# A decoder layer's setup: the modulation product with four weight groups loaded at once and multiplied in 32-column strips

## The chip, the cores and the metric

The kernel runs on one core of one Trainium2 chip, in one launch. The metric is the device time of an execution in microseconds (us). Before the change the median of three runs is 3274.16 us (3268.97 to 3295.19).

## What is computed

One layer of a hybrid decoder over 2048 tokens of 1024 channels, all in float32. A conditioning vector `c` of 1024 numbers gives six rows of 1024 numbers, the modulation, with which the layer's two halves are shifted, scaled and gated. Cut to what matters here:

```python
c_act = jax.nn.silu(c)
mod = (c_act @ w_mod[l] + b_mod[l])[:, None, :]          # (1, 1024) @ (1024, 6144)
sh1, sc1, g1, sh2, sc2, g2 = jnp.split(mod, 6, axis=-1)
u = x * (1.0 + sc1) + sh1
mix = _token_mixers(u, w_in[l], w_out[l], ...)           # projection u @ w_in, four mixers, @ w_out
x = _layer_norm(ALPHA * x + (1.0 + g1) * mix, ln1_g[l], ln1_b[l])
u = x * (1.0 + sc2) + sh2
ffn = _moe_ffn(u, w_router[l], e_bias[l], w13[l], w2[l], ws13[l], ws2[l])
x = _layer_norm(ALPHA * x + (1.0 + g2) * ffn, ln2_g[l], ln2_b[l])
```

The first two rows, `sh1` and `sc1`, are needed before anything else can start; the other four are needed later.

## The kernel before

The program has four stages, each a block in which the five engines run their own instruction streams, joined by semaphores: the setup (lines 226 to 397), the token mixers (four passes of 512 tokens), the experts, and the last layer norm. Between the setup and the mixers stands a barrier of all engines (L397): no engine begins the mixers before each has ended its part of the setup, and the queues of SyncE and ScalarE count with it.

The modulation is cut into twelve column groups of 512 (`j` from 0 to 11); a group's weights are a tile of 128 partitions by 8 rows by 512 columns. Groups 0 to 3 (`EARLY = 4`) make `sh1` and `sc1` and belong to the setup, groups 4 to 11 are spread over the first pass of the mixers.

- **GpSimd** (L245 to L284) fills constants: `ones`, the identity `ident`, masks, the selector `sel4` (1.0 in the partitions 0, 32, 64 and 96, else 0), and last, under the mark "list", a pattern with which the experts' lists are initialised.
- **SyncE** (L287 to L308) issues transfers in program order: `c`; the four weight groups into two buffers of the arena, `wm[0]` and `wm[1]`, so that group 2 waits for product 0 and group 3 for product 1; the first 512 tokens (`ut`, over the same memory as `wm[0]`) after product 2; the first of seven weight groups of the input projection (`wb[0]`, over `wm[1]`) after product 3; the weights of the groups 4 and 5 into `wm_late`, two buffers in the memory that `wout` takes later; two stores of the list pattern, and two stores of zeros. It then waits until tokens and projection weights have landed.
- **ScalarE** (L310 to L348) takes silu of `c` and makes `crep`, eight tiles of 128 by 128 in which each column repeats `c`. It issues the bias rows (`brow`, one transfer for each of the two rows) and the channel parameters (`cv`), computes two small functions, waits for product 1 and issues the 17 late loads (L332).
- **TensorE** (L350 to L364): for each early group eight products of 128 columns by 512 into one PSUM bank (L357), so that each of the 128 partitions gets the whole row. In float32 each product stands in the trace as two instructions. Then `cols`: for each of the two rows, eight products with a row of one partition as weights (L363) turn the row of 1024 into 128 partitions by 8 columns.
- **VectorE** (L366 to L396) works on some parameters, adds the bias to each group (L389), adds 1.0 to the second row (L393), and copies the columns to `shcol` and `sccol`.

Behind the barrier VectorE applies `sccol` and `shcol` to the tokens (L1015), TensorE projects them (L537: 21 tiles of 8 products, three tiles to each group of projection weights), and SyncE issues the next projection groups (L453) and weight groups (L457). The groups 4 to 11 are multiplied between the projection's tiles (L554) in the form that the setup gets now: `crep` with 32 columns only, the eight rows shared out over four strips of 32 partitions of the output, and a product with `sel4` (L543) that adds the strips.

Of the kernel before, what the change touches and what calls it, by code (L numbers as in the profile page):

```python
# [24 lines left out]
P = 128  # L25
D = 1024
# [65 lines left out]
def build(nc, t):  # L92
# [129 lines left out]
    def flat(a):  # L222
        return a[:, :, :].rearrange("p a b -> p (a b)")
# [16 lines left out]
    LATE = 17  # L240
    wm_late = [flat(wout)[:, h * DC * 512:(h + 1) * DC * 512].rearrange("p (c n) -> p c n", c=DC) for h in range(2)]
    w_mod = t["w_mod"].rearrange("(p c) n -> p c n", c=DC)
    listpat = kr[0:NE + 1, :, :, :, :].rearrange("p a b c d -> p (a b c d)").bitcast(I32)
    with nc.Block() as block:
        @block.gpsimd  # L245
        def _(pool):
            do = stepper(pool, PO)
            for a, v in ((ones, 1.0), (ident, 0.0), (maskf, 1.0), (levm, 0.0), (blk1, 0.0), (scan_keep, 1.0), (wri, 0.0),
                         (hid, 0.0), (xb, 0.0), (pd, 0.0), (pc, 0.0), (hlast, 0.0), (state, 0.0), (cum_sel, 0.0), (eye2, 0.0)):
                do(pool.memset(a[tuple([slice(None)] * len(a.shape))], v), ("set", a.name), wait=False)  # L250
            do(pool.memset(sel4, 0.0))
            for q in range(4):
                do(pool.memset(sel4[32 * q:32 * q + 1, :], 1.0))
            for j, v in enumerate((LN_EPS, 1e-12, GN_EPS, 1.0)):
                do(pool.memset(epsc[:, j:j + 1], v), ("eps", j))
            do(pool.affine_select(out=ident[:, :], in_=ident[:, :], compare_op=ALU.not_equal, fill=1.0, base=0,
                                  pattern=[[-1, P]], channel_multiplier=1))
# [28 lines left out]
        @block.sync  # L286
        def _(sp):  # L287
            sp.dma_start(small[:, 0:DC], t["c"].rearrange("a (p c) -> p (a c)", c=DC)).then_inc(XL.sem, 16)
            for j in range(EARLY):
                if j >= 2:  # L290
                    need(sp, PE, ("mod", j - 2))
                c = (WE, WO)[j % 2]
                sp.dma_start(wm[j % 2], w_mod[:, :, j * 512:(j + 1) * 512]).then_inc(c.sem, c.mark(j, 16))
            need(sp, PE, ("mod", EARLY - 2))
            sp.dma_start(ut, t["xt"][:, :, 0:TB]).then_inc(SL.sem, 16)
            need(sp, PE, ("mod", EARLY - 1))
            sp.dma_start(wb[0], t["w_in"][:, 0]).then_inc(SL.sem, 16)
            for j in range(EARLY, EARLY + 2):
                sp.dma_start(wm_late[j % 2], w_mod[:, :, j * 512:(j + 1) * 512]).then_inc(mod_loaded[j % 2], 16)
            need(sp, PO, "list")  # L300
            lv = LISTS.rearrange("(e h n) c -> e h (n c)", h=2, n=CAP // 2)
            for h in range(2):
                sp.dma_start(lv[:, h, :], listpat).then_inc(first_stored, 16)
            z = flat(hid)[:, 0:D]
            sp.dma_start(U2[SEQ:SEQ + P, :], z).then_inc(first_stored, 16)
            sp.dma_start(YACC[SEQ:SEQ + P, :], z).then_inc(first_stored, 16)
            sp.wait_ge(SL.sem, 32)
            sp.drain()  # L308

        @block.scalar  # L310
        def _(act):
            do = stepper(act, AC)

            act.wait_ge(XL.sem, 16)
# [5 lines left out]
            for r in range(2):  # L320
                act.dma_start(brow[r], t["b_mod"][0, r * D:(r + 1) * D].partition_broadcast(P)).then_inc(R0.sem, 16)
            act.dma_start(cv[:, :], t["chan"]).then_inc(R1.sem, 16)
# [11 lines left out]
            need(act, PE, ("mod", 1))  # L334
# [15 lines left out]
        @block.tensor  # L350
        def _(pe):
            need(pe, AC, ("crep", DC - 1))
            for j in range(EARLY):
                c = (WE, WO)[j % 2]
                need(pe, c, j)
                for k in range(DC):
                    mm = pe.matmul(bank[j % 4][:, :], crep[:, k, :], wm[j % 2][:, k, :], start=(k == 0), stop=(k == DC - 1))  # L357
                mm.then_inc(PE.sem, PE.mark(("mod", j)))
            for r in range(2):
                need(pe, DV, ("row", r))  # L360
                v = rows[r][0:1, :].rearrange("p (n c) -> p n c", c=DC)
                for k in range(DC):
                    mm = pe.matmul(bank[5][:, r * DC + k:r * DC + k + 1], v[:, :, k], ones[0:1, 0:1], start=True, stop=True)  # L363
            mm.then_inc(PE.sem, PE.mark("cols"))  # L364

        @block.vector  # L366
        def _(dve):
# [16 lines left out]
            do(dve.tensor_scalar(chalf[:, :], acc, 4.0, None, ALU.mult))  # L384
            dve.wait_ge(R0.sem, 2 * 16)
            for j in range(EARLY):
                r, o = j // 2, (j % 2) * 512
                need(dve, PE, ("mod", j))
                do(dve.tensor_tensor(rows[r][:, o:o + 512], bank[j % 4][:, :], brow[r][:, o:o + 512], ALU.add), ("mod", j))  # L389
                if j == 1:  # L390
                    dve.sem_inc(DV.sem, DV.mark(("row", 0)))
                if j == 3:
                    do(dve.tensor_scalar(rows[r], rows[r], 1.0, None, ALU.add), ("row", r))  # L393
            need(dve, PE, "cols")
            do(dve.tensor_copy(shcol[:, :], bank[5][:, 0:DC]))
            do(dve.tensor_copy(sccol[:, :], bank[5][:, DC:2 * DC]))  # L396
# [1783 lines left out]
```

## Time and profile before

| | |
|---|---|
| Median of three runs | 3274.16 us (3268.97 to 3295.19) |
| The profiled execution | 3276.66 us, its span 3274.9 us |
| Granted clock of TensorE over the span, mean | 0.964 of 2.4 GHz |
| Bytes moved in the span | 537.92 MB, mean 164 GB/s |
| First 330 us | TensorE busy 284.1 us, transfers at 150 GB/s |
| Last stage, from 3195 us | TensorE busy 0.0 us, VectorE 64.5 of 80 us |

PE is TensorE's products, PEld its weight loads (they overlap), DVE is VectorE, ACT ScalarE, POOL GpSimd, SP SyncE; SPq and ACTq are the instruction queues that issue transfers, and a duration there is that of the issue, not of the transfer. `arena`, `wout`, `factors` are names of memory: `arena` holds `wm`, `crep`, `ut` and `wb` in turn, `wout` holds `wm_late`, `factors` holds the first two rows. "Idle before" is how long an engine stood before an instruction, with what released it. PEclk is the granted clock of TensorE as a share of 2.4 GHz: 1.00 and 0.50 are its two levels, a value between them a mean. "Landing" is the time from a transfer's issue to its semaphore.

### The profile page before, as it was taken

The numbers are of one execution on the slowest core, as the hardware profiler recorded it, in microseconds if no ns is written. First come the engines' busy times: TensorE is split into PE (matmuls) and PEld (weight loads), VectorE is DVE, ScalarE is ACT, GpSimd is POOL, SyncE is SP. The second block draws the span as 40 slices with busy tenths as digits, with TensorE's granted clock in tenths as the row PEclk, the third lists the DMA queues.
The fourth block names the chain that finished last, engine by engine and source line by source line (L and its number), as shares of the span: only waits on it lengthen the run. The fifth ranks groups of instructions, "written<-read, shape, count | busy, mean of one in ns | idle before, by whom it ended". The sixth has DMA issues, their size and how long they took to land. (4 is left out here: it accounts for less than half of the span.)

```text
span 3274.9 us, 60231 instructions
## 1 busy us (share of the span) xinstructions
PE 2987.0 (91%) x17292; PEld 2145.6 (66%) x17293; DVE 2061.8 (63%) x3375; ACT 1051.0 (32%) x1718; POOL 1054.3 (32%) x1352
## 2 busy tenths in 40 slices
PE   7988999899989998968799999999999999999980
PEld 3436554655475447546688888888777888888770
DVE  1284778677867686655466675667666666565647
ACT  0122222222222223221244353445444444444421
POOL 2002031203020302015344444454455444444543
PEclk8989999999999999978899999999999999999995
DMA  8421221032103210143777788778888788788865
GB/s 303 178 80 46 110 97 58 2 116 91 58 2 116 106 42 2 62 151 67 212 226 230 218 267 233 230 225 279 253 255 245 234 238 247 204 248 226 258 139 218
DMA packets 113791, 537.92 MB, mean 164 GB/s; under 512 B 15572, under 2 KB 15700, under 8 KB 93066
## 3 DMA queue, kind: packets, MB, share of 16 engines
q1 hardware_dynamic: 55420, 342.92, 27.9%
q0 software_dynamic: 55888, 188.58, 24.9%
q10 hardware_dynamic: 2368, 4.81, 0.4%
q8 instruction: 81, 1.33, 0.2%
q14 instruction: 34, 0.28, 0.0%
HBM read 408.19 MB, written 128.07 MB: 164 GB/s over the span
## 5 line engine op out<-in xcount | busy, mean ns | idle before, releaser
L537 PE MATMUL bank<-arena 128*128 128x512 f32 x1344 | 592.5, 598 | 8.5 <-DVE arena L1015 8.5
L1561 PE MATMUL bank<-w_high,xt_high 128*128 (+1 forms) x1416 | 568.8, 402 | 32.1 <-DVE xt_low L1763 31.2
L1561 PE MATMUL bank<-w_high,xt_low 128*128 (+1 forms) x1416 | 556.7, 393 | 0.0
L1561 PE MATMUL bank<-w_low,xt_high 128*128 (+1 forms) x1416 | 554.9, 392 | 0.0
L537 PEld LDWEIGHTS bank<-arena 128*128 128x128 f32 x1344 | 254.1, 192 | 327.1 <-issue 314.6
L1801 DVE SCALAR_TENSOR_TENSOR yo<-bank,list_w,g2p 128x512 f32<-128x512 f32 x320 | 225.4, 746 | 262.6 <-PE bank L1579 134.3
L1744 DVE TENSOR_TENSOR w_low<-raw,w_high (+1 forms) x260 | 306.1, 1221 | 101.1 <-ACT w_high L1665 99.9
L1986 POOL DMA_INDIRECT y_acc<-yo,sidx x176 | 311.4, 1769 | 82.2 <-POOL sidx L1984 82.2
L1579 PE MATMUL bank<-w_high,ht_high 128*128 (+1 forms) x704 | 295.4, 420 | 42.9 <-issue 23.5
L1561 PEld LDWEIGHTS bank<-w_high,xt_high 128*128 128x128 f32 x1416 | 268.4, 190 | 88.7 <-issue 37.1
L1665 ACT ACTIVATE w_high<-raw (+1 forms) x260 | 260.2, 1052 | 151.0 <-issue 134.6
L1561 PEld LDWEIGHTS bank<-w_high,xt_low 128*128 128x128 f32 x1416 | 266.6, 188 | 57.0
L1561 PEld LDWEIGHTS bank<-w_low,xt_high 128*128 128x128 f32 x1416 | 267.4, 189 | 52.0
L1579 PE MATMUL bank<-w_high,ht_low 128*128 (+1 forms) x704 | 282.1, 401 | 0.0
L1579 PE MATMUL bank<-w_low,ht_high 128*128 (+1 forms) x704 | 280.3, 398 | 0.0
L1955 POOL COPY sidx<-list_tok 128x1 int32 x160 | 50.6, 316 | 583.7 <-DMA y_acc<-yo,sidx 580.4
L1702 ACT ACTIVATE hm<-bank 128x256 f32<-128x256 f32 x177 | 67.8, 383 | 514.6 <-PE bank L1561 514.6
L1763 DVE TENSOR_TENSOR xt_low<-bank,xt_high 128x512 fp32r<-128x512 f32 x326 | 209.8, 685 | 32.6 <-ACT xt_high L1683 31.1
L1779 DVE TENSOR_TENSOR hm<-hm,bank 128x256 f32<-128x256 f32 x177 | 73.9, 418 | 227.0 <-ACT hm L1702 226.2
L1961 POOL DMA_INDIRECT xg<-u_rows,gidx x167 | 193.4, 1158 | 69.6 <-POOL gidx L1959 66.1
L1540 PEld LDWEIGHTS bank<-ident,xg 128*128 128x128 f32 x1304 | 171.6, 192 | 21.9 <-DMA xg<-u_rows,gidx 8.8
L1683 ACT ACTIVATE xt_high<-bank 128x512 fp32r<-128x512 f32 x326 | 177.2, 595 | 18.7 <-PE bank L1540 9.3
(454 smaller groups left out, 4568.6 us busy)
## 6 DMA issues: line engine op xcount, KB each, us to landing
raw<-in_w SPq DMA_DIRECT2D x65, 2048.0 KB, 10.7
raw<-in_w SPq DMA_DIRECT2D x65, 1024.0 KB, 6.7
arena<-in_w_in SPq DMA_DIRECT2D x28, 1536.0 KB, 7.7
wout<-in_w_mod SPq DMA_DIRECT2D x8, 2048.0 KB, 9.3
arena<-in_w_mod SPq DMA_DIRECT2D x4, 2048.0 KB, 11.0
arena<-in_xt SPq DMA_DIRECT2D x4, 2048.0 KB, 11.5
factors<-in_x SPq DMA_DIRECT2D x16, 512.0 KB, 12.1
u_rows<-tmp SPq DMA_DIRECT2D x16, 512.0 KB, 2.6
```

Of the source, the lines that this page charges most:

```text
L537: mm = pe.matmul(bank[n % 4][:, :], wb[g % 2][:, c, (n % GRP) * P:(n % GRP + 1) * P], ut[:, c, :], start=(c == 0), stop=(c == DC - 1))
L1540: mm = pe.transpose(bank[k // 4][:, (k % 4) * P:(k % 4 + 1) * P], v[:, :, k], ident[:, :])
L1561: mm = pe.matmul(bank[2 + q][:, :], xt_p[q][xp][:, k, :], w13p[wp][:, bass.ds(par * DC + k, 1), :].rearrange("p a n -> p (a n)"), start=(k ...
L1579: mm = pe.matmul(bank[5 + h][:, :], ht_p[q][xp][:, k * P:(k + 1) * P], w2p[wp][:, bass.ds(par * 2 + k, 1), h * 512:(h + 1) * 512].rearrang ...
L1665: act.activation(w13p[0][:, bass.ds(par * DC + k * w, w), :].rearrange("p a n -> p (a n)"), raw13[:, bass.ds(par, 1), k * w * 512:(k + 1) ...
L1683: act.activation(xt_p[q][0][:, 4 * h:4 * h + 4, :].rearrange("p a b -> p (a b)"), bank[h][:, :], ACT.Copy).then_inc(xt_high, 1)
L1744: low = dve.tensor_tensor(w13p[1][:, at, :].rearrange("p a n -> p (a n)"), raw13[:, bass.ds(par, 1), k * w * 512:(k + 1) * w * 512].rearra ...
L1763: dve.tensor_tensor(xt_p[q][1][:, 4 * h:4 * h + 4, :].rearrange("p a b -> p (a b)"), turned, xt_p[q][0][:, 4 * h:4 * h + 4, :].rearrange(" ...
L1779: dve.tensor_tensor(hm[q][:, :], hm[q][:, :], bank[2 + q][:, DE:2 * DE], ALU.mult).then_inc(hm_ready, 1)
L1801: dve.scalar_tensor_tensor(out=yo[1 - q][:, c], in0=bank[5 + half][:, :], scalar=scale, in1=g2p1[:, c], op0=ALU.mult, op1=ALU.mult).then_i ...
L1961: pool.indirect_dma_start(out=xg[q][:, :], out_offset=None, in_=U2[:, :], in_offset=bass.IndirectOffsetOnAxis(ap=gidx[q][:, 0:1], axis=0)) ...
L1986: pool.indirect_dma_start(out=YACC[:, :], out_offset=bass.IndirectOffsetOnAxis(ap=sidx[q][:, 0:1], axis=0), in_=yo[q][:, :], in_offset=Non ...
```

## The change

Groups 2 and 3 get buffers of their own (the two of `wm_late`), so that all four early groups are issued one after the other. Each group is multiplied in four strips of 32 output partitions, two products for each strip. The sum of the strips is left in the rows: VectorE adds the bias in one partition only (`ident[:, 0:1]` is 1.0 in partition 0 and 0 elsewhere), and the products that make the columns take the whole 128 partitions of the row as weights and a column of `sel4` as the other operand, which adds the four strips. The columns of the first row are made after product 2, into bank 4, those of the second after product 3, into bank 5; 1.0 is added to the eight columns. Around it, waits and order move: GpSimd makes `ident` and `sel4` first, ScalarE issues its three early transfers ahead of its first wait, SyncE loads the tokens after product 0, the first projection group after product 1, and the groups 4 and 5 (into the same memory as the groups 2 and 3) after the products 2 and 3; the 17 late loads wait for product 3 instead of 1.

```diff
@@ GpSimd: order
-            for a, v in ((ones, 1.0), (ident, 0.0), (maskf, 1.0), (levm, 0.0), (blk1, 0.0), (scan_keep, 1.0), (wri, 0.0),
+            for a, v in ((ones, 1.0), (ident, 0.0)):
+                do(pool.memset(a[tuple([slice(None)] * len(a.shape))], v), ("set", a.name))
+            do(pool.affine_select(out=ident[:, :], in_=ident[:, :], compare_op=ALU.not_equal, fill=1.0, base=0,
+                                  pattern=[[-1, P]], channel_multiplier=1), "ident")
+            do(pool.memset(sel4, 0.0))
+            for q in range(4):
+                do(pool.memset(sel4[32 * q:32 * q + 1, :], 1.0), "sel4")
+            for a, v in ((maskf, 1.0), (levm, 0.0), (blk1, 0.0), (scan_keep, 1.0), (wri, 0.0),
...
@@ SyncE
+    EARLY_LOADED = (WE, WO, X0, X1S)
+    early = [*wm, *wm_late]
             for j in range(EARLY):
-                if j >= 2:
-                    need(sp, PE, ("mod", j - 2))
-                c = (WE, WO)[j % 2]
-                sp.dma_start(wm[j % 2], w_mod[:, :, j * 512:(j + 1) * 512]).then_inc(c.sem, c.mark(j, 16))
-            need(sp, PE, ("mod", EARLY - 2))
+                sp.dma_start(early[j], w_mod[:, :, j * 512:(j + 1) * 512]).then_inc(EARLY_LOADED[j].sem, 16)
+            need(sp, PE, ("mod", 0))
             sp.dma_start(ut, t["xt"][:, :, 0:TB]).then_inc(SL.sem, 16)
-            need(sp, PE, ("mod", EARLY - 1))
+            need(sp, PE, ("mod", 1))
             sp.dma_start(wb[0], t["w_in"][:, 0]).then_inc(SL.sem, 16)
             for j in range(EARLY, EARLY + 2):
+                need(sp, PE, ("mod", j - 2))
                 sp.dma_start(wm_late[j % 2], w_mod[:, :, j * 512:(j + 1) * 512]).then_inc(mod_loaded[j % 2], 16)
@@ ScalarE
+            act.dma_start(cv[:, :], t["chan"]).then_inc(R1.sem, 16)
+            for r in range(2):
+                act.dma_start(brow[r], t["b_mod"][0, r * D:(r + 1) * D].partition_broadcast(P)).then_inc(R0.sem, 16)
             act.wait_ge(XL.sem, 16)
...
-            for r in range(2):
-                act.dma_start(brow[r], t["b_mod"][0, r * D:(r + 1) * D].partition_broadcast(P)).then_inc(R0.sem, 16)
-            act.dma_start(cv[:, :], t["chan"]).then_inc(R1.sem, 16)
...
-            need(act, PE, ("mod", 1))
+            need(act, PE, ("mod", EARLY - 1))
             load(lora[:, :], t["lora"])
@@ TensorE
+            def columns(r):
+                need(pe, DV, ("mod", 2 * r + 1))
+                v = rows[r].rearrange("p (n c) -> p n c", c=DC)
+                for k in range(DC):
+                    mm = pe.matmul(bank[4 + r][:, k:k + 1], v[:, :, k], sel4[:, 0:1], start=True, stop=True)
+                mm.then_inc(PE.sem, PE.mark(("cols", r)))
+
+            need(pe, PO, "sel4")
             for j in range(EARLY):
-                c = (WE, WO)[j % 2]
-                need(pe, c, j)
-                for k in range(DC):
-                    mm = pe.matmul(bank[j % 4][:, :], crep[:, k, :], wm[j % 2][:, k, :], start=(k == 0), stop=(k == DC - 1))
+                pe.wait_ge(EARLY_LOADED[j].sem, 16)
+                for i in range(2):
+                    for q in range(4):
+                        mm = pe.matmul(bank[j][32 * q:32 * q + 32, :], crep[:, 2 * q + i, 0:32], early[j][:, 2 * q + i, :],
+                                       start=(i == 0), stop=(i == 1))
                 mm.then_inc(PE.sem, PE.mark(("mod", j)))
-            for r in range(2):
-                need(pe, DV, ("row", r))
-                v = rows[r][0:1, :].rearrange("p (n c) -> p n c", c=DC)
-                for k in range(DC):
-                    mm = pe.matmul(bank[5][:, r * DC + k:r * DC + k + 1], v[:, :, k], ones[0:1, 0:1], start=True, stop=True)
-            mm.then_inc(PE.sem, PE.mark("cols"))
+                if j == 2:
+                    columns(0)
+            columns(1)
@@ VectorE
+            need(dve, PO, "ident")
             dve.wait_ge(R0.sem, 2 * 16)
             for j in range(EARLY):
                 r, o = j // 2, (j % 2) * 512
                 need(dve, PE, ("mod", j))
-                do(dve.tensor_tensor(rows[r][:, o:o + 512], bank[j % 4][:, :], brow[r][:, o:o + 512], ALU.add), ("mod", j))
-                if j == 1:
-                    dve.sem_inc(DV.sem, DV.mark(("row", 0)))
-                if j == 3:
-                    do(dve.tensor_scalar(rows[r], rows[r], 1.0, None, ALU.add), ("row", r))
-            need(dve, PE, "cols")
-            do(dve.tensor_copy(shcol[:, :], bank[5][:, 0:DC]))
-            do(dve.tensor_copy(sccol[:, :], bank[5][:, DC:2 * DC]))
+
+                do(dve.scalar_tensor_tensor(out=rows[r][:, o:o + 512], in0=brow[r][:, o:o + 512], scalar=ident[:, 0:1],
+                                            in1=bank[j][:, :], op0=ALU.mult, op1=ALU.add), ("mod", j), wait=False)
+            need(dve, PE, ("cols", 0))
+            do(dve.tensor_copy(shcol[:, :], bank[4][:, 0:DC]))
+            need(dve, PE, ("cols", 1))
+            do(dve.tensor_scalar(sccol[:, :], bank[5][:, 0:DC], 1.0, None, ALU.add))
```

## Rows read from the trace of the kernel before

**Rows 1.** The page: busy time by engine, and two groups of part 5.

```profile
PE 2987.0 (91%) x17292; PEld 2145.6 (66%) x17293; DVE 2061.8 (63%) x3375; ACT 1051.0 (32%) x1718; POOL 1054.3 (32%) x1352
...
L537 PEld LDWEIGHTS bank<-arena 128*128 128x128 f32 x1344 | 254.1, 192 | 327.1 <-issue 314.6
...
L1801 DVE SCALAR_TENSOR_TENSOR yo<-bank,list_w,g2p 128x512 f32<-128x512 f32 x320 | 225.4, 746 | 262.6 <-PE bank L1579 134.3
```

**Rows 2.** Stages: length, busy PE, PEld, DVE, ACT, POOL, then clock, DMA share, GB/s.

```profile
0.00:13.50 13.50, 0.00 (x0) 0.01 (x1) 0.02 (x1) 3.95 (x11) 11.80 (x35) 1.00 0.82 279
...
13.50:17.50 4.00, 3.93 (x5) 1.85 (x6) 1.41 (x9) 1.69 (x3) 3.08 (x15) 1.00 0.99 370
...
17.50:23.00 5.50, 5.50 (x13) 2.32 (x12) 3.27 (x19) 0.00 (x0) 4.25 (x20) 1.00 0.03 13
...
32.00:35.50 3.50, 3.50 (x5) 1.42 (x6) 0.00 (x0) 0.00 (x0) 0.00 (x0) 0.51 1.03 327
...
52.00:57.00 5.00, 3.29 (x14) 3.20 (x14) 0.33 (x2) 0.00 (x0) 0.00 (x0) 0.56 1.04 422
...
57.00:63.20 6.20, 0.00 (x0) 0.00 (x0) 0.00 (x0) 0.00 (x0) 0.00 (x0) 0.50 1.03 382
```

**Rows 3.** Timeline of TensorE: start, duration (us), line, count, [idle before <-releaser].

```profile
13.57 16.38 PE L357 MATMUL bank<-arena 128*128 128x512 f32 x32 [13.57 <-DMA arena<-in_w_mod]
31.90 15.70 PE L357 MATMUL bank<-arena 128*128 128x512 f32 x32 [1.95 <-DMA arena<-in_w_mod]
47.52 7.76 PE L363 MATMUL bank<-ones,factors 1*128 1x1 f32 x32
63.81 23.73 PE L537 MATMUL bank<-arena 128*128 128x512 f32 x48 [8.53 <-DVE arena L1015]
87.48 1.92 PE L554 MATMUL bank<-wout,arena 128*32 128x512 f32 x16
```

**Rows 4.** Timeline of SyncE's queue at the setup's end; durations are the issues' own.

```profile
48.02 1.27 SPq L299 DMA_DIRECT2D wout<-in_w_mod  x2
...
49.34 11.63 SPq L303 DMA_DIRECT2D expert_lists<-factors  x1
...
61.80 0.42 SPq L306 DMA_DIRECT2D y_acc<-hid  x1
...
63.16 0.33 SPq L453 DMA_DIRECT2D arena<-in_w_in  x1
```

**Rows 5.** Single lines: loads of L293 (first two), L299 (first), L453 (first).

```profile
L293 SPq DMA_DIRECT2D arena<-in_w_mod x2: 651/664/677, 1.2 to 2.0; - x2
...
DMA to landing us min/median/max: 12.2/14.5/16.8
...
L299 SPq DMA_DIRECT2D wout<-in_w_mod x1: 544/544/544, 48.0 to 48.0; - x1
...
DMA to landing us min/median/max: 16.4/16.4/16.4
...
L453 SPq DMA_DIRECT2D arena<-in_w_in x1: 333/333/333, 63.2 to 63.2; - x1
...
DMA to landing us min/median/max: 17.1/17.1/17.1
```

**Rows 6.** Timeline of ScalarE, its queue: last replicas, first and last late load.

```profile
4.14 0.97 ACT L318 ACTIVATE arena<-ones,small 128x128 f32<-128x128 f32 x3
...
30.04 0.34 ACTq L332 DMA_DIRECT2D lora<-in_lora  x1
...
40.65 0.66 ACTq L332 DMA_DIRECT2D ebias<-in_e_bias  x1
```

**Rows 7.** Timeline of VectorE: the setup's last copy, first instructions behind the barrier.

```profile
55.59 0.17 DVE L396 COPY sccol<-bank 128x8 f32<-128x8 f32 x1
63.21 1.00 DVE L1015 TENSOR_SCALAR arena<-arena,sccol,shcol 128x512 f32<-128x512 f32 x2 [7.46 <-PEq L397]
```

**Rows 8.** Timeline of GpSimd: its last instruction of the setup.

```profile
26.78 1.04 POOL L284 IOTA factors<- 65x1024 int32 x1
```

More of the change, by code:

```diff
@@ L247, in _ @@
             do = stepper(pool, PO)
-            for a, v in ((ones, 1.0), (ident, 0.0), (maskf, 1.0), (levm, 0.0), (blk1, 0.0), (scan_keep, 1.0), (wri, 0.0),
+            for a, v in ((ones, 1.0), (ident, 0.0)):
[6 more added lines that the diff above has]
+            for a, v in ((maskf, 1.0), (levm, 0.0), (blk1, 0.0), (scan_keep, 1.0), (wri, 0.0),
                          (hid, 0.0), (xb, 0.0), (pd, 0.0), (pc, 0.0), (hlast, 0.0), (state, 0.0), (cum_sel, 0.0), (eye2, 0.0)):
                 do(pool.memset(a[tuple([slice(None)] * len(a.shape))], v), ("set", a.name), wait=False)
-            do(pool.memset(sel4, 0.0))
-            for q in range(4):
-                do(pool.memset(sel4[32 * q:32 * q + 1, :], 1.0))
             for j, v in enumerate((LN_EPS, 1e-12, GN_EPS, 1.0)):
                 do(pool.memset(epsc[:, j:j + 1], v), ("eps", j))
-            do(pool.affine_select(out=ident[:, :], in_=ident[:, :], compare_op=ALU.not_equal, fill=1.0, base=0,
-                                  pattern=[[-1, P]], channel_multiplier=1))
             for j in range(4):
```

## The prediction

> **What bounds the kernel now.** I read the page's busy times first, then the setup by stages, then the timelines of its five queues. TensorE is busy 91% of the span [rows 1], but that says nothing of the stretch that is changed: the setup ends at a barrier, VectorE gets through it at 63.21 us and TensorE multiplies again at 63.81 [rows 3, 7]. Everything behind the barrier starts from there, and TensorE then works without a gap (48 instructions in 23.73 us, no idle time before the next group) [rows 3]. So the change is worth what it moves the barrier, less what the work behind it gives back.
>
> What puts the barrier at 63.2? TensorE is not last: its four products fill 13.57 to 29.95 and 31.90 to 47.60, the columns run to 55.28 [rows 3], and VectorE has the scale column at 55.76 [rows 7]. The transfers stand nearly still for 5.5 us (13 GB/s from 17.5 to 23.0) because only two buffers take the weight groups and the third load waits for the first product [rows 2]. The last to arrive is SyncE: its first list store takes 11.63 us to issue (49.34 to 60.97), its last store is issued by 62.22 [rows 4], and VectorE goes on 0.99 us later. That store is stuck behind loads that were issued ahead of it: the fifth group was issued at 48.02 and lands 16.4 us later, at 64.4 [rows 4, 5], so the store gets through 3.4 us before that landing. The setup is therefore bound by the chain of product, load, product, load, and at its end by the queue of transfers that this chain has made late.
>
> **The change, part by part.** Sizes below are element counts times 4 bytes: a weight group 2.10 MB, a bias row pair 1.05 MB, the tokens' first block 2.10 MB, the first projection group 1.57 MB, the 17 late loads 3.67 MB.
>
> *Loads.* Groups 0 and 1 land at 13.5 and 18.8 (12.2 us after 1.2, 16.8 after 2.0) [rows 5]; by 17.5 the 5.30 MB of both, the biases and the small inputs have moved, which agrees with 13.5 x 279 + 4.0 x 370 = 5.25 MB [rows 2], so a landing is told about 1.3 us after its last byte. Groups 2 and 3 now follow at once. With 390 GB/s (between 382 and 422 where the queue is full) [rows 2] they add 5.4 us each: landing 24.1 and 29.5, in place of waiting for products. The transfer queue, not TensorE, sets these times. Whether SyncE's issue of the third or fourth load blocks, as the list store's does [rows 4], does not matter: the queue is then full.
>
> By the Trainium skill, page DMA: Bandwidth & Descriptors, section Specifications, memory yields one core about 358 GB/s; by that the fourth group would land at about 30.5, and the gain would be about 1 us smaller. The trace disagrees: 422 GB/s from 52 to 57 [rows 2].
>
> *Products.* Eight products of 32 columns run four abreast. The same shape stands in the trace: 16 instructions in 1.92 us, between two full-width groups [rows 3]. Against 32 instructions in 15.70 us for two full-width groups, a group falls from about 7.9 us to 1.92 at 2.4 GHz, and to twice that, 3.8, at 1.2 GHz. Which? After 1.95 us of idling the granted clock stood at 0.51, the lower of the two, for 3.5 us [rows 2, 3]; the new bursts are parted by similar gaps, so I count mostly the lower level.
>
> A rule speaks against mixing shapes: the Trainium skill, TensorEngine Tiling (Array Packing), section Tiling Modes, says that a change of tiling mode drains TensorE. The trace bounds that drain at 1.92 - 4 x 0.42 (13 instructions in 5.50 us) [rows 2] = 0.24 us for a group with both its switches, so by the rule or without it the sum stays the same.
>
> *Columns.* 32 instructions took 7.76 us [rows 3], 3.9 us for each of the two halves. They now have 128 rows of weights in place of one, a form that the setup does not show. From below 3.9 (one row costs no less than that now), from above twice the 192 ns of a wide weight load [rows 1] for each of 16 instructions, 6.1, as at the low clock; I take 3.9, as the count of instructions is the same and a row has it. The first half now stands between products 2 and 3, and this is a new place in line: product 3 cannot start before 24.1 + 1.9 to 3.8 + 3.9 = 29.9 to 31.8, though its load lands at 29.5. It ends at 31.8 (high clock) to 35.6 (low). With the low clock for the columns and product 3 (while columns ran before, the clock fell to a mean of 0.56) [rows 2] and part of it for product 2, I take **34.5**.
>
> *VectorE.* Its four additions become multiply-adds of the same size (746 ns in another stage) [rows 1], the pass that adds 1.0 to a whole row shrinks to eight columns. Behind product 3: 0.9 + columns 3.9 + copies 0.4, scale column at about 39.7. That is not last.
>
> *ScalarE.* Three issues move ahead of the replicas, which now end at 5.11 [rows 6]; at most some 1.6 us later is still far ahead of 13.5, and if that cover were gone it would cost those 1.6. The 17 late loads wait for product 3 in place of product 1 (30.04 before). Their issue takes 11.27 us, 30.04 to 41.31 [rows 6], and ScalarE can't reach the barrier earlier: 34.5 + 11.3 = 45.8, and with the 0.99 us of the barrier **46.8**. This was hidden by 20 us before and is what is late next.
>
> *SyncE.* The token load waits for product 0 (17.4 at the low clock), the first projection group for product 1, the fifth weight group for product 2, the sixth for product 3; all are issued while the queue is full, so no byte waits. Bytes: from 28.3 on, 5.77 MB for tokens, projection and fifth group, and about 1.2 MB of late loads mixed in, at 390 GB/s: landing 28.3 + 17.9 + 1.2 = 47.4. The list store gets through 3.4 us before (44.0), the remaining issues take 1.25, the barrier 0.99: 46.2. Two chains end within 1 us of each other; I take the later, 46.8.
>
> *GpSimd.* Identity and selector move to the front, before 5 us. Its lists ended at 27.8 [rows 8]; a few added waits move that by about 1 us, hidden by SyncE's request for them after 34.
>
> *Behind the barrier.* TensorE's start moves from 63.8 to 47.4 and is cold in both (0.50 before it) [rows 2]. Its first further need is projection group 1, at 89.4 before, 73.0 then. Its load landed at 80.3 [rows 5]; now 14.5 MB lie between 28.3 and it, 37 us at 390 GB/s, landing 66.7. A margin of 6 us is left of 9, so nothing is given back.
>
> **Sum.** 63.2 - 46.8 = 16.4 us off the profiled execution's 3276.7 us (1.8 us outside its span): 3260.3. That execution is 2.5 us above the median of the three runs, so against them **3258 us**, 0.5% less. The unknown costs move it: both chains early and high clock, barrier at 43.8, gain 19.4, 3255; wide column loads at their upper bound (product 3 and the end 2.2 later), 3260.
>
> **Rivals.**
> 1. *The issue stays blocked* (0.17). The two hardware queues may hinder each other, so that ScalarE's 17 issues, now beside a full SyncE queue, stretch, or the list store again waits 11.6 us from the sixth group's issue. Then SyncE ends at 35 + 11.6 + 1.3 and more with the late loads' 3.67 MB ahead of it (9.4 us): barrier at 49 to 57, gain 6 to 14, time 3260 to 3268, about 3264. For it: the 11.63 us row, and late loads that share the engines. Against: before, the late issues ran beside a load at a DMA share near 1.0 and took 11.27 all the same.
> 2. *The strips don't overlap here* (0.02): 16 instructions then cost a full group, product 3 ends near 42, barrier near 54, 3265. Against: 1.92 us for the same form.
> 3. *Slower: projection group 1 comes late* (0.02). The transfers, packed into one stretch with small rows among them, fall below the pace that TensorE needs. It gives back time when group 1 lands after 73, which is 14.5 MB in 43 us, 335 GB/s; it makes the kernel slower only where it lands after 89.4, under 242 GB/s. At 200 GB/s it lands at 102, 13 us later than now: 3287. The lowest rate with a full queue is 327 [rows 2], so the point is far off.
> 4. *No change that shows* (0.04): other work in the mixing stage swallows the start.
>
> The forecast keeps 0.75.
>
> **Range and chances.** The mechanisms span 3255 to 3268. The runs shown lie from 5 below to 21 above their median, so a median of a few runs can stray by several us: 3245 to 3271 holds 8 in 10. Over 1% is 33 us, about what a measurement of this kernel can tell from no change; the whole setup before the barrier holds less than twice that, and no case gains it. Faster 0.05, within 0.92, slower 0.03, the outer two left to scatter and to rival 3.
>
> **What would show it.** Weight groups landing about 5.4 us apart with no stretch of idle transfers before 40; strips of 16 instructions in 1.9 to 3.8 us; eight-column batches of about 3.9 us; product 3 ending near 34.5; ScalarE's last issue near 46; VectorE behind the barrier at 46.8; projection group 1 landed before TensorE asks. A barrier above 50, or TensorE waiting at its fourth projection tile, would make the forecast wrong; a barrier below 43 would show that neither issuing chain holds it.

## The result, and the profile after

Timed in 20 runs each, the changed kernel has a median of 3280.0 us (3254.0 to 3292.3) and the kernel before 3296.0 us (3267.8 to 3308.2). The ratio is 0.9948, interval 0.9927 to 0.9970: half a per cent faster, by some 10 to 24 us. The medians differ by 15.9 us, where 16.4 were forecast; the time itself lies 9 us above the stated range, because the kernel before, over twenty runs, stands 22 us higher than the median of the three runs that the prediction was set against. The profiled execution after has a span of 3261.6 us against 3274.9.

The setup after, first TensorE (start, duration in us, line, count, what it waited for):

```profile
14.04 3.64 PE L369 MATMUL bank<-arena 128*32 128x512 f32 x16 [14.04 <-DMA arena<-in_w_mod]
19.36 3.64 PE L369 MATMUL bank<-arena 128*32 128x512 f32 x16 [1.69 <-DMA arena<-in_w_mod]
24.78 1.92 PE L369 MATMUL bank<-wout,arena 128*32 128x512 f32 x16 [1.78 <-DMA wout<-in_w_mod]
26.64 3.97 PE L361 MATMUL bank<-arena,factors 128*128 128x1 f32 x16
30.54 3.48 PE L369 MATMUL bank<-wout,arena 128*32 128x512 f32 x16
34.89 3.97 PE L361 MATMUL bank<-arena,factors 128*128 128x1 f32 x16 [0.88 <-DVE factors L401]
49.53 23.16 PE L547 MATMUL bank<-arena 128*128 128x512 f32 x48 [10.67 <-DVE arena L1025]
```

Read beside [rows 3]: the groups 0 to 2 start 5.3 and 5.4 us apart, each released by its own load; product 3 has no wait noted because it stands behind the first row's columns, not behind its load. Product 3 ends at 34.02. The columns cost 3.97 us a batch, with 128 rows of weights, beside 3.9 with one.

The stages (length, busy us and count of PE, PEld, DVE, ACT, POOL, then clock, DMA share, GB/s), beside [rows 2]:

```profile
17.50:23.00 5.50, 3.81 (x20) 0.59 (x16) 0.75 (x1) 0.00 (x0) 4.26 (x20) 1.00 1.05 387
...
40.00:44.00 4.00, 0.00 (x0) 0.00 (x0) 0.00 (x0) 0.00 (x0) 0.00 (x0) 0.50 1.08 362
44.00:48.90 4.90, 0.00 (x0) 0.00 (x0) 0.00 (x0) 0.00 (x0) 0.00 (x0) 0.50 1.04 399
```

The stretch in which the transfers stood at 13 GB/s runs at 387. And from 40 to the barrier nothing computes, while the transfers are full. What is waited for stands in the queues of SyncE and ScalarE (durations are the issues' own) and in VectorE's timeline:

```profile
34.67 9.78 SPq L305 DMA_DIRECT2D expert_lists<-factors  x1
...
44.85 1.30 SPq L307 DMA_DIRECT2D u_rows<-hid  x1
46.19 1.75 SPq L308 DMA_DIRECT2D y_acc<-hid  x1
48.88 0.85 SPq L463 DMA_DIRECT2D arena<-in_w_in  x1
```
```profile
34.14 0.34 ACTq L334 DMA_DIRECT2D lora<-in_lora  x1
...
43.15 0.45 ACTq L334 DMA_DIRECT2D ebias<-in_e_bias  x1
```
```profile
38.97 0.17 DVE L406 TENSOR_SCALAR sccol<-bank 128x8 f32<-128x8 f32 x1 [4.06 <-PE bank L361]
48.93 1.46 DVE L1025 TENSOR_SCALAR arena<-arena,sccol,shcol 128x512 f32<-128x512 f32 x3 [9.80 <-PEq L407]
```

The scale column is ready at 39.1, ScalarE has issued its last load by 43.6, SyncE its last store by 47.94; VectorE goes on 0.99 us later. The barrier moved from 63.2 to 48.9 us, 14.3 us, and SyncE's stores end last, as they did before [rows 4]; the experiments below test whether they hold it.

### The profile page after: what moved, and what is told of

It reads as the page before. It is cut to its first block and busy times, and to the rows that moved or that the text cites. A ratio compares the mean times of both kernels' runs of the same rounds, so it can differ in the third digit from the quotient of the medians.

```text
span 3261.6 us, 60228 instructions
## 1 busy us (share of the span) xinstructions
PE 2964.9 (91%) x17292; PEld 2133.4 (65%) x17293; DVE 2064.6 (63%) x3374; ACT 1051.2 (32%) x1718; POOL 1059.7 (32%) x1352
## 5 line engine op out<-in xcount | busy, mean ns | idle before, releaser
L1971 POOL DMA_INDIRECT xg<-u_rows,gidx x167 | 204.2, 1223 | 69.2 <-POOL gidx L1969 65.7
## 6 DMA issues: line engine op xcount, KB each, us to landing
factors<-in_x SPq DMA_DIRECT2D x16, 512.0 KB, 12.3
```

The source lines that it names most:

```text
L1971: pool.indirect_dma_start(out=xg[q][:, :], out_offset=None, in_=U2[:, :], in_offset=bass.IndirectOffsetOnAxis(ap=gidx[q][:, 0:1], axis=0)) ...
```

## The experiments

The barrier of a run is the start of VectorE's first instruction behind it. It is read from one trace for each run and does not depend on what the rest of the execution does; so most questions on the setup are settled there.

### The kernel before against itself

> The kernel before, unchanged, timed against itself. The prediction was worked out against a median of three runs, 3274 us, while twenty runs of the same kernel gave 3296. Theory L1, the level wanders from execution to execution by tens of us inside the experts' stage: ratio 1.000 within 0.005, single runs between 3265 and 3308, and the barrier at 63.2 us and the start of the third token load (1008.7 us) nearly unmoved while the start of the last stage (3198.6 us) lies elsewhere by up to 30 us. Theory L2, the setup or the mixers wander: the barrier or the third token load move by 10 us or more. Theory L3, the sum was wrong: the runs all lie near 3274.

Median 3297.1 us (3269.5 to 3305.0), ratio 0.9996 (0.9966 to 1.0027). The kernel before, run beside it 35 times, lies between 3266.1 and 3307.4. Theory L3 falls. In the trace the barrier stands at 63.5 (63.2 before), the third token load at 1002.4 (1008.7), the last stage begins at 3199.1 (3198.6). This pair alone does not show L1: the token load moved by 6.3 us and the last stage by 0.5. From the third token load to the last stage (what is left of the mixers, and the experts) it is 2196.7 us here, 2189.9 before and 2192.9 in the changed kernel; the six traces below in which the experts' stores are left as they are have 2188.0 to 2220.6. Split at the first adding store of the experts, these nine traces agree ahead of it (440.4 to 441.5 us from the third token load) and differ behind it (1746.8 to 1779.4 us to the last stage). That is L1: the level wanders in the experts' stage by some 30 us, and between the barrier and the third token load by 8 (939 to 947 us).

### Strips without the four loads at once

```diff
-    early = [*wm, *wm_late]
+    early = [*wm, *wm]
...
             for j in range(EARLY):
+                if j >= 2:
+                    need(sp, PE, ("mod", j - 2))
...
-            need(sp, PE, ("mod", 0))
+            need(sp, PE, ("mod", 2))
...
-            need(sp, PE, ("mod", 1))
+            need(sp, PE, ("mod", 3))
...
             for j in range(EARLY, EARLY + 2):
-                need(sp, PE, ("mod", j - 2))
```

> The changed kernel with only the loads undone: the third and fourth weight group wait again for product 0 and 1 and use the first two buffers; strips and everything else stay. Theory S, the strips alone break the chain, because a product of 3.6 us frees the buffer almost at once: group 2 lands at about 26.4 instead of 24.8, group 3 near 32, product 3 ends near 36, VectorE gets through the barrier at about 51, 2 us later than the changed kernel (48.9). Theory P, the four loads at once are the gain: the barrier goes back to 58 to 63.

Barrier at 55.8, between the two theories: ratio 0.9978 (0.9944 to 1.0013). The loads and products came about as theory S has them (product 3 from 33.70 to 37.34; near 36 was expected). But the tokens (29.6 in place of 17.7 us) and the projection group (37.4 in place of 23.1) are issued later, as they take the memory of buffers that are now used twice, and the list stores stand behind them:

```profile
39.10 12.64 SPq L306 DMA_DIRECT2D expert_lists<-factors  x2
51.79 1.25 SPq L308 DMA_DIRECT2D u_rows<-hid  x1
53.09 1.75 SPq L309 DMA_DIRECT2D y_acc<-hid  x1
```

So theory S was incomplete: the four buffers save little on the products (3.3 us at the end of product 3) and more (the rest of 6.9 us at the barrier) on what follows them in SyncE's queue.

### Four loads at once without the strips

```diff
-                for i in range(2):
-                    for q in range(4):
-                        mm = pe.matmul(bank[j][32 * q:32 * q + 32, :], crep[:, 2 * q + i, 0:32], early[j][:, 2 * q + i, :],
-                                       start=(i == 0), stop=(i == 1))
+                for k in range(DC):
+                    mm = pe.matmul(bank[j][:, :], crep[:, k, :], early[j][:, k, :], start=(k == 0), stop=(k == DC - 1))
...
-  v[:, :, k], sel4[:, 0:1]
+  v[:, :, k], ident[:, 0:1]
```

> The changed kernel with only the strips undone: eight products of 128 columns for each group (every partition then holds the whole row, and the products that make the columns take partition 0 alone through a column of the identity); the four loads at once stay. Theory S: the four products need 6.8 to 13.6 us each, product 3 ends at about 46 to 49 with the columns of the first row before it, the late loads and SyncE's sixth group follow it, and VectorE gets through the barrier at 58 to 61. Theory P: the loads were the limit, and the barrier stays within 2 us of 48.9.

Barrier at 66.1, 2.9 us later than in the kernel before; ratio 0.9997 (0.9967 to 1.0028). Product 3 ends at 48.0, as theory S has it, but the barrier is not at its 58 to 61: it is held by ScalarE, whose late loads start behind product 3 and now take 17.1 us to issue, not 9.5:

```profile
48.07 0.34 ACTq L334 DMA_DIRECT2D lora<-in_lora  x1
48.45 2.75 ACTq L334 DMA_DIRECT2D wri<-in_w_rg  x4
51.23 4.00 ACTq L334 DMA_DIRECT2D wri<-in_w_ig  x4
55.26 2.09 ACTq L334 DMA_DIRECT2D wrt<-in_w_router  x1
57.39 2.46 ACTq L334 DMA_DIRECT2D g1p<-in_b_mod  x1
59.88 1.47 ACTq L334 DMA_DIRECT2D sh2r<-in_b_mod  x1
...
64.62 0.51 ACTq L334 DMA_DIRECT2D ebias<-in_e_bias  x1
```

Same issues, same line as in the changed kernel, where `g1p` took 0.45 us to issue and here 2.46. An issue of either queue is thus no fixed cost. SyncE, for its part, had its stores issued by 51.2. Theory P falls: without the strips the four loads at once bring nothing at the barrier, as long as the late loads wait for product 3. In the kernel before they wait for product 1, so the 2.9 us hold that difference too; four loads at once with the late loads behind product 1 were not run.

### SyncE's stores behind the barrier

```diff
@@ setup, SyncE
-            for h in range(2):
-                sp.dma_start(lv[:, h, :], listpat).then_inc(first_stored, 16)
-            sp.dma_start(U2[SEQ:SEQ + P, :], z).then_inc(first_stored, 16)
-            sp.dma_start(YACC[SEQ:SEQ + P, :], z).then_inc(first_stored, 16)
@@ mixers, SyncE, first pass, behind the issue of projection group 1
+            (the same four stores)
```

> The changed kernel with SyncE's four stores (two of the lists, two of zeros) moved behind the barrier, right after the issue of projection group 1; nothing is left out. Theory Q, SyncE's blocked issue holds the barrier: it moves from 48.9 to 44.6, where ScalarE's last late load (issued by 43.6, plus 1.0) holds it, and the time falls by about 4 us more. Theory A, ScalarE's 17 late loads hold it together with SyncE: the barrier stays between 47 and 49. Theory B, the bytes of tokens and projection weights hold it: also no move. If the stores cost the mixers what they cost the setup, the start of the second token load (342.3) stays where it is though the barrier moves.

ScalarE's last issue and VectorE's first instruction behind the barrier:

```profile
45.53 1.28 ACTq L327 DMA_DIRECT2D ebias<-in_e_bias  x1
```
```profile
47.80 1.46 DVE L1025 TENSOR_SCALAR arena<-arena,sccol,shcol 128x512 f32<-128x512 f32 x3 [6.29 <-PEq L400]
```

The barrier stands 0.99 us behind ScalarE's last issue, so the holder has changed as theory Q said. It moved by only 1.1 us and not by 4.3, because the late loads, waiting for product 3 as before (its end: 36.4 here, 34.0 in the changed kernel), began 2.4 us later in this execution and the last of them took 1.28 us to issue in place of 0.45: the weight groups landed 0.8 to 0.9 us later, and product 2 took 3.28 us at a granted clock of 0.57, in place of 1.92 at 1.00. Theory A is right in its number. How close the two queues are changes from trace to trace: with both in the setup they ended 4.3 us apart in the changed kernel (43.60 and 47.94), and 0.9 apart in its copy without the addition, further down (44.28 and 45.17). The second token load is issued at 342.1 (342.3 in the changed kernel), so the 1.1 us are not seen there. Ratio to the kernel before 0.9930 (0.9897 to 0.9963).

### Both issuing queues behind the barrier

```diff
@@ as above, and ScalarE:
-            need(act, PE, ("mod", EARLY - 1))
-            load(lora[:, :], t["lora"])
-            ...
@@ mixers, ScalarE, ahead of its first tile
+            load(lora[:, :], t["lora"])
+            ...
```

> The changed kernel with SyncE's four stores and ScalarE's 17 late loads both moved behind the barrier (the loads to the start of ScalarE's part of the mixers, before its first tile); nothing is left out. Theory A, the two issuing queues alone hold the barrier: with both gone VectorE's scale column (39.1 in the changed kernel, 41.5 with the stores late) and the landing of projection group 0 are what is left, and the barrier stands at 40 to 43 in place of 48.9; the start of the second token load moves by as much, to about 335 to 337 (from 342.3), and the time falls by another 6 to 8 us against the changed kernel. Theory B, the transfers themselves hold it: the late loads' bytes only move behind, TensorE then waits at its fourth tile for projection group 1 or at the first late group, and the second token load starts at 341 or later.

```profile
31.45 3.25 PE L343 MATMUL bank<-wout,arena 128*32 128x512 f32 x16
35.58 3.97 PE L335 MATMUL bank<-arena,factors 128*128 128x1 f32 x16 [0.88 <-DVE factors L375]
41.45 22.32 PE L528 MATMUL bank<-arena 128*128 128x512 f32 x48 [1.90 <-DVE arena L1023]
63.70 1.92 PE L545 MATMUL bank<-wout,arena 128*32 128x512 f32 x16
65.56 7.13 PE L528 MATMUL bank<-arena 128*128 128x512 f32 x16
```
```profile
39.66 0.17 DVE L380 TENSOR_SCALAR sccol<-bank 128x8 f32<-128x8 f32 x1 [4.06 <-PE bank L335]
40.85 0.55 DVE L1023 TENSOR_SCALAR arena<-arena,sccol,shcol 128x512 f32<-128x512 f32 x1 [1.03 <-PEq L381]
```

Theory A: the barrier stands at 40.85, 1.0 us behind the scale column, and TensorE goes from the first three tiles to the late group and the fourth tile without a wait, so the transfers are not short there. The second token load comes at 334.2 (342.3 in the changed kernel). This version is ahead of both kernels in the trace up to the experts; in whole times its median is 3276.1 us, ratio to the kernel before 0.9934 (0.9901 to 0.9967), an interval that overlaps that of the change. The further 6 to 8 us that were expected against the changed kernel are thus not settled by whole times here.

### The two parts, with no issue in the way

> Strips with only two buffers for the weight groups (the third and fourth load wait for product 0 and 1), and both issuing queues moved behind the barrier as in the run before. It shows what the four loads at once are worth where no issue hides it. Product 3 then ends at 37.3, the scale column stands at 42.5, but projection group 0 can only be issued at 37.4 (it lies over the buffer of group 3) and lands about 9 to 11 us later: barrier at 47 to 49 against 40 to 43 with four buffers. If the loads at once are worth nothing, the barrier is the same within 1 us.

This run and the next have one execution each (3257.0 and 3282.0 us), so only their barriers are read. Barrier at 47.77 us; the scale column is ready at 42.89 and VectorE then idles 4.89 us. The projection group, issued at 37.83 behind product 3, lands 9.1 us later, at 46.9, 0.8 us ahead of the barrier. So the four loads at once are worth 6.9 us here (47.77 - 40.85), as expected, and the worth lies in the early issue of the projection weights.

> Full-width products (strips undone) with the four loads at once, and both issuing queues moved behind the barrier. It shows what the strips are worth where no issue hides it. Product 3 ends at 48.0 and the scale column stands at 53.1 in the run with full width and the queues in place: barrier at 54, against 40 to 43 with strips, so 11 to 13 us for the strips. If instead the barrier comes at 45 or earlier, the products are not on the path.

Barrier at 56.65. Scale column at 55.63, 2.5 us later than expected, since product 3 took 9.95 us in place of 7.11, with a granted clock of 0.50 in its first 4.4 us. So the strips are worth 15.8 us here (56.65 - 40.85), where 11 to 13 were expected.

The barriers side by side, in us, from one trace each:

| | stores and late loads in the setup | behind the barrier |
|---|---|---|
| full width, two buffers (before) | 63.2 | not run |
| full width, four buffers | 66.1 | 56.65 |
| strips, two buffers | 55.8 | 47.77 |
| strips, four buffers (the change) | 48.9 | 40.85 |

The first row is not quite of a kind with the others: besides width and buffers, the kernel before has its late loads behind product 1, the others behind product 3.

### Where the level wanders: the addition in the experts' scatter

```diff
-                                        in_=yo[q][:, :], in_offset=None, compute_op=ALU.add).then_inc(y_added[q], 16)
+                                        in_=yo[q][:, :], in_offset=None).then_inc(y_added[q], 16)
```

> The kernel before, with the addition left out of the experts' scatter: GpSimd's indirect stores into the rows of the result overwrite instead of adding, waits and order unchanged. It asks where the level of the kernel before wanders by 40 us (3266 to 3307). Theory L1a, the adding stores: each has to read the rows before it writes them, and in some executions they land late (7.8 us instead of 7.2 in the disturbed stretch) and hold VectorE's next output; without the addition the runs lie within 10 us of each other and below 3275. Theory L1b, the wandering has another source in the experts' stage, gathers or weight loads: the runs still spread over 25 us or more.

Median 3206.9 us, all runs between 3203.7 and 3209.4: a width of 5.7 us against 41 for the kernel before on the same chip. The level falls by 92 us as well, so the adding store is on the path for much of the stage. Two things go with the addition: an adding store takes GpSimd 1.61 us to issue, a plain one 1.02 (medians of 176), and it lands later (7.1 to 7.5 us, against 6.1 in the repeated run without it). The waits of VectorE and GpSimd in the experts' stage suggest how this reaches the path (engine, line, what it waited for: us in total, times, longest), first an execution of 3278.6 us (the kernel before against itself), then one of 3283.5 with an experts' stage 18 us longer (the stores behind the barrier), then this one:

```profile
POOL sidx L1955 <- DMA y_acc<-yo,sidx: 587.7, 157, 9.3
DVE yo L1801 <- POOLq L2006: 166.2, 47, 11.5
```
```profile
POOL sidx L1965 <- DMA y_acc<-yo,sidx: 611.6, 156, 9.2
DVE yo L1811 <- POOLq L2016: 254.7, 76, 10.9
```
```profile
POOL sidx L1955 <- DMA y_acc<-yo,sidx: 394.1, 129, 8.3
DVE yo L1801 <- POOLq L2006: 1.9, 1, 1.9
```

GpSimd waits for each adding store to land before it frees the output buffer (the release at L2006), and VectorE's next output waits for that: 166 us in one execution, 255 in another, 2 without the addition. Median landings are 7.1 and 7.5 us in the first two. What is not told apart: whether the longer issue or the later landing makes the 92 us; and without the addition the stores are so far off the path that a disturbance of another origin would be hidden as well.

### The change on a quiet level

> The kernel before with the addition left out of the experts' scatter, once more, as the measure for the two runs that follow on the same chip: 3203 to 3210 us.

> The changed kernel with the addition left out of the experts' scatter. Without the wandering of the adding stores the change itself is to be seen: if the setup's gain (14.3 us at the barrier, some 3 to 4 us more or less by TensorE's clock in the first pass) is all there is and stays, the median lies 13 to 18 us below the same kernel before without the addition, near 3191, and the runs within 10 us of each other. If the experts' stage takes part of the gain back, the difference is under 10 us.

> The changed kernel with stores and late loads behind the barrier, the addition left out of the experts' scatter: 22.5 us at the barrier (63.2 to 40.8), so a median 20 to 24 us below the kernel before without the addition, near 3185, 7 to 9 us below the changed kernel. If what the barrier gained is lost behind it, it lies with the changed kernel within 3 us.

On one chip, five runs each, all without the addition:

| | median us | runs | less than before | barrier us |
|---|---|---|---|---|
| kernel before | 3208.0 | 3203.9 to 3212.1 | | 62.3 |
| the change | 3190.5 | 3189.2 to 3192.1 | 17.4 | 46.2 |
| and both queues behind the barrier | 3185.6 | 3179.6 to 3192.3 | 22.4 | 41.8 |

No two runs of the first two rows overlap. The change is worth 17.4 us, inside the expected 13 to 18, and nothing is given back in the experts' stage. The third row lies 4.9 us below the second, not the 7 to 9 that were expected, and their runs overlap: the barriers of these two traces are 4.3 us apart, not 8.1. The same setup as in the changed kernel came to its barrier at 46.2 here and at 48.9 there, so a single trace has that term to about 3 us.

### The adding stores to fixed rows

```diff
-                    places(sidx[q], j)
+                    pool.tensor_copy(sidx[q][:, 1:2], row_id[:, 4 * q:4 * q + 1]).then_inc(idx_ready, 1)
+                    pool.wait_ge(idx_ready, 1)
```

> The kernel before with the experts' adding stores sent to fixed, consecutive rows (0 to 127 and 512 to 639 in turn) in place of the rows of each block's tokens: the adding stays, the scattering is left out. Theory L1a, the addition makes the level wander: runs still spread over 25 us or more, between 3260 and 3308. Theory L1c, the scattered addresses do: the runs lie within 10 us of each other.

Runs from 3247.4 to 3292.4, median 3272.3 (3298.3 for the kernel before beside it): the width is 45 us, so the scattered addresses are not what makes the level wander; theory L1c falls. L1a holds in the form "with the addition the level wanders, without it it does not"; that a late landing is the cause is not shown. Its lower end (3260) was missed, as fixed, consecutive rows lower the level by 26 us.

## Why the prediction was right or wrong, point by point

- **The reference level: the step that failed.** "That execution is 2.5 us above the median of the three runs, so against them 3258 us", and the range from runs "5 below to 21 above their median". Three runs gave 3274.2; twenty gave 3296.0. The gain was set against a median that two low runs out of three had made; of the twenty, five lie at or below 3274.2, so the draw of three was low by chance. Against 3296.0 the same 16.4 us give 3279.6; 3280.0 was measured. The term that was mis-sized is thus the level of the kernel before, by 22 us, and with it the range, which let a median stray by several us only: 41 us of wandering from execution to execution are the rule in this kernel, and are gone without the addition in the experts' scatter (5.7 and 8.2 us). That 1% is about what can be told from no change was wrong as well: twenty runs of each kernel tell half a per cent.
- **The gain: right, its closeness in part luck.** 16.4 us forecast; the medians differ by 15.9 (10 to 24), by 17.4 on the quiet level. In the one pair of traces the barrier gave only 14.3 and the first pass another 4.2, mostly by the clock, which the forecast did not have; on the quiet level the barrier moved by 16.1 (62.3 to 46.2).
- **Loads: right.** Landings 24.8 and 30.2 against 24.1 and 29.5, at 387 to 408 GB/s through 35.5 us. The forecast's bounds for a full queue, 382 to 422, left out the 327 and 370 of [rows 2]; the 390 taken from them held. The limit of about 358 GB/s per core, which DMA: Bandwidth & Descriptors of the Trainium skill lists in its section Specifications as half of what a pair of cores shares, did not bind here, in a program that runs on one core.
- **Products and columns: right in the end, with two errors that cancel.** Product 3 ended at 34.0 (forecast 34.5): product 2 began 0.7 us late with its load, and took 1.92 us at a granted clock of 1.00, where part of the lower level was counted. Products 0 and 1 took 3.64 us as forecast, but not by the reason given: the granted clock is 1.00 there too (17.50:23.00 above), and why they took the time that the lower level would give stays open. The lower level shows at product 3 (3.48 us; 0.55 from 30.5 to 34.1). The columns took 3.97 us in both batches, at granted clocks of 0.97 and 0.78. The drain on a change of tiling mode, of which TensorEngine Tiling (Array Packing) of the Trainium skill speaks in its section Tiling Modes, adds no more here than in [rows 3]: product 2 took 1.92 us again, with products of another shape behind it.
- **ScalarE: the chain was named right, its place was not.** Its issues took 9.5 us (34.14 to 43.60), not 11.3, so it would have let the barrier go at 44.6 and not at 46.8. With the stores late it holds the barrier, at 47.8.
- **SyncE: the list store as worked out, the two behind it not.** It got through at 44.45 (44.0 forecast), 3.3 us before the fifth group's landing at 47.8, the distance that was read from the trace before. But the remaining issues took 3.5 us instead of 1.25 (the zero stores 1.30 and 1.75 against 0.37 and 0.42 before), so SyncE ended last, and the barrier came 2.1 us behind the forecast. The landing of the fifth group (issued at 26.8) and, for the next point, of projection group 1 (issued at 48.9):

```profile
L301 SPq DMA_DIRECT2D wout<-in_w_mod x1: 545/545/545, 26.8 to 26.8; - x1
...
DMA to landing us min/median/max: 21.0/21.0/21.0
```
```profile
L463 SPq DMA_DIRECT2D arena<-in_w_in x1: 848/848/848, 48.9 to 48.9; - x1
...
DMA to landing us min/median/max: 21.0/21.0/21.0
```

- **Behind the barrier: right that nothing is given back.** Projection group 1 landed at 69.9 (66.7 forecast), 3 us ahead of the late group at 72.6 and 4.6 ahead of TensorE's need at 74.5. The 14.5 MB ahead of it were too few: the sizes in the profile add up to 15.2 with the two list stores at 520 KB each, about 2 of the 3.2 us. What was not foreseen is a gain: the first pass was 4.2 us shorter in the trace after (second token load 293.4 us behind the barrier, 297.6 before). 3.6 us of it are the clock, below.
- **Rival 1, the blocked issue**, came true in part. In the changed kernel the list store was held for 9.78 us, which the forecast had counted too, and the zero stores stretched, which it had not; the barrier at 48.9 lies just outside the rival's 49 to 57. In two experiments it came true outright: 12.3 us for a list store with two buffers, 17.1 us for the late loads at full width.

## What to carry to other kernels

A setup that ends in a barrier can be held by a queue that has not yet issued its last transfer, as in both kernels here, and their issues waited while transfers were backed up: move issues that nobody needs yet behind the barrier (8.1 us at the barrier in one pair of traces, 4.3 in another) before shaving products. Before a time is forecast to half a per cent, find out how far the kernel's own level wanders; a part of the path may be quieted in a copy of the kernel, so that a small gain is seen in five runs. The halves of a change need not add up: four loads at full width brought nothing (66.1 against 63.2), the strips with two buffers 7.4 us (55.8), both together 14.3.

## What the runs showed of the hardware

In these setups the issue of one transfer on SyncE's or ScalarE's queue took from 0.3 us to 12.3 us. It went with what was queued ahead: the list store got through 3.4 us before the landing of the fifth weight group in the kernel before, 3.3 in the changed kernel, and 3.9 with the strips and two buffers.

After a wait of 9.54 us in the first pass TensorE's granted clock rose from 0.50 at different times in executions of the same code. In the trace before, the group after that wait and the first behind it:

```profile
211.33 3.78 PE L591 MATMUL bank<-tmp,lora 64*128 64x512 f32 x4
215.04 16.35 PE L537 MATMUL bank<-arena 128*128 128x512 f32 x32
```

and the same instructions after the change:

```profile
196.48 2.50 PE L601 MATMUL bank<-tmp,lora 64*128 64x512 f32 x4
198.91 14.00 PE L547 MATMUL bank<-arena 128*128 128x512 f32 x32
```

The granted clock is 0.50 from 211.3 to 219.0 in the first; in the second it is 0.79 from 196.5 to 199.0 and 1.00 behind. It is 3.6 us for nothing that the change does: the kernel before against itself took 2.06 us for the first of the two groups, and without the addition it has both (2.08 and 14.00 us in one execution, 3.78 and 16.45 in another).

With adding stores from GpSimd the time of this kernel wanders by some 40 us in 3300, without the addition by 3 to 13 (four runs of five or six executions each). They land later in the longer executions: in the nine traces the median is 7.1 or 7.2 us where the stretch from the first of them to the last stage took up to 1755.2 us, and 7.4 or 7.5 where it took over 1770. Why, and whether the adding stores cause it or only let it through to the path, stays open; the runs exclude only the scatter of their rows as the cause.
